# A mixture of experts with all of the second matrix in three terms, and two of twelve subtractions on GpSimd

**Profiler page.** How to read it: one execution, slowest core, us unless ns; L and a number is a source line. 1 busy time by engine, 2 the same in 40 slices (tenths; PEclk the granted TensorE clock), 3 DMA queues, 4 the chain that set the end, 5 groups by cost and what they waited for, 6 DMA issues and landing times.

```text
span 4314.8 us, 86077 instructions
## 1 busy us (share of the span) xinstructions
PE 3992.2 (93%) x37579; PEld 3088.9 (72%) x37579; DVE 2501.7 (58%) x3158; ACT 1611.6 (37%) x1964; POOL 103.9 (2%) x96
## 2 busy tenths in 40 slices
PE   7987998999999897898899979898899999999996
PEld 5866885688887775888388658544677777777774
DVE  5966774322231675776433344563677877777783
ACT  3244332200021345332200233452565666656563
POOL 0000000000000000000000000000000000000000
PEclk9989999999999998999999989998899999999998
DMA  5430001111122332000222231301799999999994
GB/s 220 174 118 3 4 4 62 49 59 69 59 70 83 131 147 89 4 4 11 91 98 98 79 117 58 138 10 64 280 348 352 348 349 345 345 346 348 354 349 165
DMA packets 114125, 651.89 MB, mean 151 GB/s; under 512 B 15008, under 2 KB 15008, under 8 KB 55968
## 3 DMA queue, kind: packets, MB, share of 16 engines
q1 hardware_dynamic: 101344, 610.74, 38.0%
q0 software_dynamic: 12464, 36.38, 3.2%
HBM read 637.55 MB, written 27.46 MB: 154 GB/s over the span
## 4 chain that ended last, share of the span: by engine, by line
PE 84%; DVE 9%; ACT 3%; issue 2%; DMA 1%; SPq 0%; DVEq 0%; POOL 0%; POOLq 0%; ACTq 0%
PE psum L847 55%; PE psum L1591 17%; PE psum L1617 5%; PE psum L1608 4%; PE psum L1584 1%; DVE work L2003 1%; DVE xt L1971 1%; DVE work L2325 1%; PE psum L1575 1%; PE psum L1565 1%; PE psum L1444 1%; DMA ring<-stream 0%; ACT work L2753 0%; DMA xt<-x_wide 0%; ACT work L2998 0%
## 5 line engine op out<-in xcount | busy, mean ns | idle before, releaser
L847 PE MATMUL psum<-ht_parts,ahead_parts 128*128 128x512 f32 (+3 forms) x2176 | 725.2, 350 | 0.7 <-DVE ht_parts L2167 0.7
L847 PE MATMUL psum<-work 64*64 64x64 f32 (+2 forms) x12950 | 558.2, 240 | 70.0 <-ACT work L2753 25.5
L847 PEld LDWEIGHTS psum<-work 64*64 64x64 f32 (+1 forms) x12950 | 448.9, 138 | 144.2 <-issue 66.0
L847 PE MATMUL psum<-work_parts,ring_parts 128*128 128x512 f32 (+1 forms) x1504 | 540.5, 360 | 0.0
L847 PE MATMUL psum<-work_parts,ahead_parts 128*128 128x512 f32 (+1 forms) x1408 | 494.9, 362 | 17.7 <-ACT work_parts L2611 15.6
L847 PEld LDWEIGHTS psum<-ht_parts,ahead_parts 128*128 128x128 f32 (+2 forms) x2176 | 397.4, 185 | 64.9 <-DVE ring_parts L2160 1.5
L847 PEld LDWEIGHTS psum<-work_parts,ring_parts 128*128 128x128 f32 x1504 | 285.9, 190 | 46.6 <-issue 1.7
L847 PEld LDWEIGHTS psum<-work_parts,ahead_parts 128*128 128x128 f32 x1408 | 266.0, 190 | 63.2 <-issue 21.8
L847 PE MATMUL psum<-xt_parts,ahead_parts 128*128 128x512 f32 (+5 forms) x768 | 264.0, 345 | 16.9 <-ACT xt_parts L2611 12.9
L1591 PE MATMUL psum<-work_parts 128*128 128x512 f32 x1024 | 273.6, 394 | 0.0
L2450 DVE TENSOR_TENSOR ring_parts<-ring,work_parts 128x2048 fp32r<-128x2048 f32 x97 | 221.8, 2287 | 76.3 <-ACT work_parts L3072 76.3
(11 more groups left out here) (350 smaller groups left out, 6849.0 us busy)
## 6 DMA issues: line engine op xcount, KB each, us to landing
ring<-stream SPq DMA_DIRECT2D x192, 1024.0 KB, 4.9
ring<-w_in SPq DMA_DIRECT2D x192, 1024.0 KB, 6.9
ht<-w_in SPq DMA_DIRECT2D x64, 1024.0 KB, 6.4
ht<-w_out SPq DMA_DIRECT2D x64, 1024.0 KB, 7.4
ring<-w_out SPq DMA_DIRECT2D x64, 1024.0 KB, 7.1
xt<-x_wide SPq DMA_DIRECT2D x8, 391.5 KB, 15.5
xt<-x_wide POOLq DMA_DIRECT2D x1, 3132.0 KB, 10.9
xt_rows<-xt POOLq DMA_DIRECT2D x8, 391.5 KB, 2.7
```

What stands on the lines that cost most here:

```text
L847: mm = pe.matmul(*args, **kwargs)
```

**Timings so far.**

| | before |
|---|---|
| median of three runs | 4306.52 us (4304.78 to 4315.79) |
| the profiled execution, its time and its span | 4316.86 us, 4314.8 us |
| PE / DVE / ACT / POOL busy, whole span | 93% / 58% / 37% / 2% |
| in the expert loop, 3700 to 3800 us: PE / DVE / ACT / POOL busy | 100.00 / 77.18 / 59.57 / 7.89 us |
| granted clock and DMA share in that stretch | 1.00 and 0.95 |
| a turn of the loop (bias product at 3718.93 us to that at 3756.78 us) | 37.85 us |
| ScalarE's copy of one slot to fp32r | 1913 ns |

**Computes.**

```python
def expert_block(args):
    xb, e = args
    hcat = xb @ w_in[e] + b_in[e]
    x_glu = jnp.minimum(hcat[:, :D_FF_2], SWIGLU_LIMIT)
    x_lin = jnp.clip(hcat[:, D_FF_2:], -SWIGLU_LIMIT, SWIGLU_LIMIT)
    act = x_glu * jax.nn.sigmoid(SWIGLU_ALPHA * x_glu) * (x_lin + 1)
    return act @ w_out[e] + b_out[e]
```

**Patch.**

`OUT_SPLIT` goes from 2 to 4, so that all four slots of `w_out` are split and multiplied in three terms, and the branch with the exact products goes. A turn then has twelve slots to split. The high parts get a sixth buffer, which lies over the tokens' rows, so its first use waits until these are out. Of the twelve subtractions of a turn, those of slots 9 and 11 are taken from VectorE and given to GpSimd, which counts them on a semaphore of its own, `low_ready_pool`; TensorE waits on that semaphore for these slots. The semaphore `places_out` is dropped and its waits use `table_in`. In GpSimd's program the two subtractions stand after the gather and the scatter of each turn of its loop.

```diff
-EXPERT_RING, HIGHS = 6, 5
-OUT_SPLIT = 2
+EXPERT_RING, HIGHS = 6, 6
+OUT_SPLIT = 4
+POOL_SLOTS = (9, 11)
...
+            def split_low(r, e, j):
+
+                pool.wait_ge(high_ready, split_count(r, e, j))
+                k = eslot(r, e, j)[0] % EXPERT_RING
+                pool.tensor_tensor(low_slots[k], raw_slots[k], highs[j % HIGHS].bitcast(F32), ALU.subtract).then_inc(low_ready_pool, 1)
...
                     gather(r * NE + e)
                     if e > 1:
                         scatter(r * NE + e - 2)
+                    for j in POOL_SLOTS:
+                        split_low(r, e, j)
...
                 for h in range(OUT_SPLIT):
                     n = eslot(r, e, j0 + h)[0]
                     high, low = (t.rearrange("p (f c) -> p f c", f=2) for t in (highs[(j0 + h) % HIGHS], low_slots[n % EXPERT_RING]))
-                    pe.wait_ge(low_ready, split_count(r, e, j0 + h))
+                    pe.wait_ge(*low_landed(r, e, j0 + h))
                     for f in range(2):
                         a = slice(P * (2 * h + f), P * (2 * h + f) + P)
-                        for k, (lhs, wt) in enumerate(((e_act_high_r, high), (e_act_high_r, low), (e_act_low, high))):
+                        for k, (lhs, wt) in enumerate(((e_act_high, high), (e_act_high, low), (e_act_low, high))):
                             for c in range(2):
...
-                for h in range(OUT_SPLIT, 4):
-                    n = eslot(r, e, j0 + h)[0]
-                    wt = raw_slots[n % EXPERT_RING].rearrange("p (f c) -> p f c", f=2)
-                    pe.wait_ge(*eslot_landed(r, e, j0 + h))
-                    for f in range(2):
-                        for c in range(2):
-                            mm = flush(pe.matmul(psum[:, 6 + c, :], e_act_high[:, P * (2 * h + f):P * (2 * h + f) + P], wt[:, f, 512 * c:512 * c + 512],
-                                                 start=False, stop=(h == 3 and f == 1)))
...
                     for j in range(3 if start else 2, KT if start else SPLIT_SLOTS):
-                        split_low(r, e, j)
+                        if j not in POOL_SLOTS:
+                            split_low(r, e, j)
```

**Outcome.** Run time went up by 10.0%.

The changed kernel takes 4740.68 us (median of 4 runs, 4733.08 to 4750.28) against 4306.99 us for the kernel before: a ratio of 1.1004 (95% interval 1.0977 to 1.1031), 434 us slower. The profiled execution has a span of 4730.9 us.

What follows compares the result with a forecast made beforehand. The prediction had TensorE setting the pace before, then waiting for a late gather: landing at 38 us, then transposes, 10.8 us of products and 2 us, 51 us a turn, 13 us more, 390 us over 30 turns: 4695 us (4600 to 4820).

Steps and rivals of the forecast that it cites:

- When slot 11 is ready: Expert loop: slot 11's transfer issued 18.6 us into the turn, landed 7.8 us later at 26.4 us, copied by ScalarE at 28.4 us.
- The subtraction on GpSimd: GpSimd, ahead of the next gather: by estimate twice VectorE's 2.29 us, ending 33 us into the turn.
- The gather: Next expert's tokens, issued behind GpSimd's subtractions: lands in half of 9.9 us as the stream runs dry, at 38 us.
- The sum: Expert loop: gather landed at 38 us, then transposes, 10.8 us of products and 2 us: 51 us, 390 us over 30 turns.
- The clock: TensorE's clock falling in the pauses: named only as one reason for the upper bound, 4820 us.
- What the arithmetic was to give: TensorE in the expert loop: 24 split products replace 16 exact ones, giving back about 1.5 us a turn, 46 us in all.
- the case that the gather stays early: GpSimd's order misread, gather stays early, only the 1.5 us a turn counts: 4265 us; chance of faster 0.04.

**Why the prediction was right.**

The prediction said 4695 us (4600 to 4820), 4740.68 us was measured, against 4306.99 us for the kernel before. The main cause of the loss is the one it named: GpSimd takes its instructions in the order of the program, and the two subtractions were put in front of the gather of the next expert's tokens. With the gather alone moved ahead of them, all arithmetic kept, the kernel took 4346.52 us, 394 us below the changed kernel, which lost 434 us; so nine tenths of the loss go back to the place of that one instruction. With a mere wait on GpSimd instead of its subtractions the kernel took 4618.03 us, against 4325.27 us without the wait: so a late issue costs 293 us with no arithmetic on GpSimd at all.

Point by point:

- **When slot 11 is ready.** The prediction had its transfer, the last of a turn that GpSimd needs, issued 18.6 us into the turn, landed at 26.4 us and copied by ScalarE at 28.4 us. In the changed kernel it was issued at 18.5 us and the copy ended at 25.6 us, 2.8 us earlier: such a transfer lands in 5.0 us there (median) and not in 7.8 us. Why it lands sooner was not isolated; the stream was full in that stretch too (DMA share 0.98 over the first 21.8 us of the turn shown).
- **The subtraction on GpSimd.** It was put at twice VectorE's 2.29 us. The first took 4.60 us. The second took 5.99 us: VectorE's subtraction of slot 10 was still running in its first 1.6 us. The chain ended at 31.7 us instead of the 33 us forecast, the two errors partly cancelling. The Trainium skill, "GPSIMD Engine Reference", section "Elementwise — side-by-side cycle accounting", gives 4497 ns for a float32 `tensor_tensor` of 2048 columns. The 4.60 us here agree within 3%.
- **The gather.** Half of its 9.9 us under a full stream was assumed, as the stream would run dry. It landed 5.4 us after its issue in the turn shown, 5.2 us in the median, with 82 GB/s on the DMA engines in the pause.
- **The sum.** Forecast: transposes at 38 us, a turn of 51 us, 390 us in 30 turns. Measured, in the 30 turns with a late gather: transposes at 36.9 us on average, a turn of 51.67 us against 37.76 us before, 417 us; the first turn makes it 419 us. So the mechanism held, and the size of a turn nearly. That it came so near is in part luck. The forecast's own terms add up to 51.8 us and not to 51 (38 us, 1.0 us of transposes, 10.8 us of products, 2 us to the next turn), and 51.8 us fits only because two errors hide a term that was left out, the clock: the transposes started 1.1 us earlier than forecast, and the 2 us were 0.8 us in the turn shown. Of the missing 46 us the slip from 51.8 to 51 makes 24 us. Most of the rest is scatter between executions: the profiled ones are 416 us apart, the medians 434 us.
- **The clock.** It was left to the upper bound of the range. In the pause the granted clock fell from 1.00 to 0.62, in the first 4.9 us behind it it was 0.69, averages between the lower level of 1.2 GHz and the full 2.4 GHz. The eight transposes and the twelve products behind them took 1.97 and 3.67 us, against 1.03 and 3.03 us in the kernel with the early gather. From start to end that is 5.30 against 3.82 us, 1.5 us in this turn, about 45 us if all 30 are like it, and belongs in the sum. The transposes' 1.97 us is nearly twice 1.03 us, as the lower of the two levels would give.
- **What the arithmetic was to give.** The prediction credited 1.5 us a turn for 24 split products instead of 16 exact ones, as TensorE set the pace, and set 4265 us for the case that the gather stays early. This is the step that failed. With the gather early the kernel took 4346.52 us, with all subtractions on VectorE and the gather early 4325.27 us; neither beats the kernel before (4314.61 us beside them). TensorE does have less to do: over the loop it is busy 36.8 us of a turn of 38.74 us in the first, 36.5 us of 37.93 us in the second, against 37.5 us of 37.64 us before. But it then stands for 1.9 and 1.4 us a turn. It no longer sets the pace: with all twelve subtractions on VectorE the chain that ends last runs from the last transfer of `w_out` (6.9 us) over ScalarE's copy (1.9 us) and VectorE's subtraction of slot 11 (2.3 us) to VectorE's four instructions of the activations, which stand behind that subtraction in its program, and on to the low part that TensorE needs first in the next turn. Before, VectorE had no slot 10 or 11 to subtract: it began the activations 25.2 us into the turn, and with all twelve subtractions at 30.4 us (28.2 us where GpSimd helps). So VectorE repeats GpSimd's mistake in small: work that waits for the turn's last weights stands ahead of work that others wait for. VectorE is busy 85% of the loop where GpSimd helps and 89% where it does not, against 78% before. No run moved the activations ahead of that subtraction, so their share, and that of the stream of weights in the chain, stay open.

The help of GpSimd was worth less than nothing even with the gather early: the kernel with VectorE alone is 21 us faster. The traces show a reason. In the changed kernel VectorE's subtraction of slot 10, 2.29 us elsewhere, takes 4.2 us; it started at 3817.78 us while GpSimd's ran until 3819.81 us, and ended 2.15 us after that. GpSimd's next one took 5.99 us and ended 4.37 us after VectorE's. A small cast of VectorE, 0.22 us in the kernel before, takes 1.91 us and ends just when GpSimd does (3826.41 and 3826.33 us). So in these rows the two took turns and did not share. The Trainium skill, "SBUF — State Buffer", section "Who interferes with whom", says that a VectorE instruction with two inputs in SBUF contends with a GpSimd instruction that reads SBUF, and that their shared port pair is an exclusive lock. The times of the subtractions agree; the cast reads one tile and is not a case of that rule. Whether this is all of the 21 us was not isolated.

**What to carry to other kernels.**

Before work is given to an idle engine, look at what else that engine does in program order: here a gather that costs it 1 us was issued 20 us before its use and landed in 9 us, so it had 11 us of slack. A subtraction that waits for the last weights of the turn used up all of it, and TensorE stood for 13 us more. Place such work behind the issues that others wait for, and judge it by when its inputs are ready and not by its length. And before less work on TensorE is credited as time, follow the chain that feeds it: here the last transfer, its copy, its subtraction and the activations behind it took over as soon as TensorE had less to do, and the credit of 1.5 us a turn never showed.

**What the runs showed of the hardware.**

- A pause of TensorE costs more than its length. Behind a pause of 14.1 us the clock was at 0.69 for 4.9 us, and 8 transposes and 12 products took 5.30 us, where they took 3.82 us without a pause. Behind one of 7.3 us, in the kernel with the mere wait on GpSimd, it was at 0.55 for 6.3 us, and they took 6.51 us. That the shorter pause was the dearer is no rule: from the transposes to the next turn the changed kernel took 14.3 to 15.7 us from turn to turn, that other kernel 14.3 to 15.8 us. What decides was not examined.
- GpSimd's issue of the same gather takes 1.05 us in the kernel before and 1.35 to 2.92 us in the others; its landing takes 9.3 us (median) beside a full weight stream (344 GB/s over the loop) and 5.2 us where that stream has run nearly dry (82 GB/s in the pause).
